# Squared-ReLU MLP: one fused VectorE operation per up unit, squaring on ScalarE, and another order of the first down products

## The diff under test

VectorE now forms max(v, 0) times the norm's factor in one operation from PSUM; ScalarE squares that and rounds the square to the high half; VectorE forms the low half of a unit right after, before it turns to the next unit. TensorE takes the shares of the first two down units in pairs of chunks (chunks 0 and 1 of unit 0, chunks 0 and 1 of unit 1), and then chunks 2 and 3 in turn as before.

```diff
                 for j in range(HID):
-                    vec += [f"scaled{j}", f"squared{j}"] + ([f"lo{j - 1}"] if j else [])
-                vec += [f"lo{HID - 1}"] + [f"sum{m}" for m in range(KC)]
+                    vec += [f"scaled{j}", f"lo{j}"]
+                vec += [f"sum{m}" for m in range(KC)]
                 self.vec = Steps(sem(f"{name}_vec"), vec)
-                self.act = Steps(sem(f"{name}_act"), [f"hi{j}" for j in range(HID)])
+                self.act = Steps(sem(f"{name}_act"), [f"{n}{j}" for j in range(HID) for n in ("squared", "hi")])
...
-                    for k in range(HID):
-                        v.wait(pe, f"lo{k}", g)
-                        for m in range(2):
-                            if k == 0:
-                                v.wait(pe, f"scaled{m + 2}", g)
-                            pe_share(pe, 0, m, k, HID, (h_hi, h_lo), 4 * m + k, k == HID - 1)
+                    for m, k in ((0, 0), (0, 1), (1, 0), (1, 1), (0, 2), (1, 2), (0, 3), (1, 3)):
+                        if m == 0:
+                            v.wait(pe, f"lo{k}", g)
+                        if k == 0:
+                            v.wait(pe, f"scaled{m + 2}", g)
+                        pe_share(pe, 0, m, k, HID, (h_hi, h_lo), 4 * m + k, k == HID - 1)
...
                     v.wait_last(dve, g)
-                    v.done(dve.tensor_tensor(t3(ssq[:]), unit(j % 2), t3(rstd[:]), ALU.mult), f"scaled{j}")
-                    v.wait_last(dve, g)
-                    v.done(dve.scalar_tensor_tensor(sq[:, j % 2], ssq[:], 0.0, ssq[:], ALU.max, ALU.mult),
-                           f"squared{j}")
-                    if j:
-                        self.lo(dve, g, j - 1)
-                self.lo(dve, g, HID - 1)
+                    v.done(dve.scalar_tensor_tensor(t3(ssq[:]), unit(j % 2), 0.0, t3(rstd[:]), ALU.max, ALU.mult),
+                           f"scaled{j}")
+                    self.lo(dve, g, j)
...
                     for j in range(HID):
-                        self.vec.wait(act, f"squared{j}", g)
+                        self.vec.wait(act, f"scaled{j}", g)
+                        self.act.done(act.activation(sq[:, j % 2], ssq[:], ACT.Square), f"squared{j}")
+                        self.act.wait(act, f"squared{j}", g)
                         self.act.done(act.activation(h_hi[:, j], sq[:, j % 2], ACT.Copy), f"hi{j}")
```

## What the kernel has to compute

```python
h = rms_norm(x, p['norm_mlp_pre'][layer])
h = jnp.square(jax.nn.relu(h @ p['w_up'][layer])) @ p['w_down'][layer]
x = x + rms_norm(h, p['norm_mlp_post'][layer])
```

## The kernel as it stood

| what | value |
|---|---|
| time, median of 3 runs | 2878.26 us (2874.91 to 2879.32) |
| profiled execution, its own time | 2878.83 us |
| its span in the trace | 2877.1 us |
| busy: TensorE matmuls, VectorE, ScalarE, GpSimd | 94%, 52%, 20%, 37% |
| MLP stretch 600 to 1200 us: TensorE busy, granted clock | 587.74 us, 1.00 |
| MLP stretch 2200 to 2800 us: TensorE busy, granted clock | 593.48 us, 1.00 |
| VectorE line 673, `scaled`, 64 times, mean | 1258 ns |
| VectorE line 675, `squared`, 64 times, mean | 2209 ns |
| ScalarE line 712, `hi`, 64 times, mean | 1088 ns |
| VectorE line 695, `lo`, 64 times, mean | 3165 ns |

### One profiled run, no edit

How to read it: one execution, slowest core, us unless ns; L and a number is a source line. 1 busy time by engine, 2 the same in 40 slices (tenths; PEclk the granted TensorE clock), 3 DMA queues, 4 the chain that set the end, 5 groups by cost and what they waited for, 6 DMA issues and landing times.

```text
span 2877.1 us, 40626 instructions
## 1 busy us (share of the span) xinstructions
PE 2715.2 (94%) x16567; PEld 2580.3 (90%) x16567; DVE 1487.3 (52%) x1634; ACT 570.5 (20%) x880; POOL 1051.8 (37%) x414
## 2 busy tenths in 40 slices
PE   8979889989999999999999999977999999999997
PEld 6966579889999999999999999966989999999996
DVE  4983653714433444365667666665372344234437
ACT  4001542300000000034333443432130000000002
POOL 2532235476666666530000000010534444443542
PEclk9985799999999999999999999988999999999998
DMA  4332021352322222313111211202101111111111
GB/s 142 104 77 66 1 75 60 130 201 103 117 109 109 109 109 111 144 47 141 68 61 68 74 71 65 87 33 76 52 29 46 44 44 44 44 44 44 47 48 68
DMA packets 88993, 223.82 MB, mean 78 GB/s; under 512 B 22887, under 2 KB 38280, under 8 KB 88728
## 3 DMA queue, kind: packets, MB, share of 16 engines
q1 hardware_dynamic: 69280, 178.82, 17.8%
q10 hardware_dynamic: 19592, 43.32, 4.1%
HBM read 163.34 MB, written 58.74 MB: 77 GB/s over the span
## 4 chain that ended last, share of the span: by engine, by line
PE 63%; DVE 9%; ACT 3%; issue 2%; DMA 0%; POOL 0%; DVEq 0%; SPq 0%; ACTq 0%; POOLq 0%
PE ps L335 42%; PE ps L1708 6%; PE ps L1769 3%; PE ps L344 3%; DVE lev L1835 2%; ACT lev L1962 2%; DVE h_lo L695 2%; PE ps L415 2%; PE ps L448 1%; PE ps L462 1%; DVE ck L1835 1%; DVE ssq L673 1%; DVE cum L1835 1%; PE ps L1809 1%; DVE raw L1835 1%
## 5 line engine op out<-in xcount | busy, mean ns | idle before, releaser
L257 POOL TENSOR_TENSOR w_hi<-w_raw,ones 128x1024 fp32r<-128x1024 f32 x148 | 362.0, 2446 | 1603.1 <-PE ps L1708 653.4
L335 PE MATMUL ps<-a_hi,w_hi 128*128 128x352 f32 x1896 | 613.7, 324 | 11.7 <-POOL w_lo L259 9.3
L335 PE MATMUL ps<-a_hi,w_lo 128*128 128x352 f32 x1896 | 612.0, 323 | 0.0
L335 PE MATMUL ps<-a_lo,w_hi 128*128 128x352 f32 x1896 | 609.7, 322 | 0.0
L259 POOL TENSOR_TENSOR w_lo<-w_raw,w_hi 128x1024 fp32r<-128x1024 f32 x148 | 432.0, 2919 | 11.6
L335 PEld LDWEIGHTS ps<-a_hi,w_hi 128*128 128x128 f32 x1896 | 356.7, 188 | 13.7 <-POOL w_lo L259 5.8
L335 PEld LDWEIGHTS ps<-a_lo,w_hi 128*128 128x128 f32 x1896 | 358.6, 189 | 0.0
L335 PEld LDWEIGHTS ps<-a_hi,w_lo 128*128 128x128 f32 x1896 | 357.3, 188 | 0.0
L335 PE MATMUL ps<-h_hi,w_hi 128*128 128x352 f32 x1056 | 343.9, 326 | 6.1 <-POOL w_lo L259 6.0
L335 PE MATMUL ps<-h_hi,w_lo 128*128 128x352 f32 x1056 | 341.8, 324 | 0.0
L335 PE MATMUL ps<-h_lo,w_hi 128*128 128x352 f32 x1056 | 340.2, 322 | 0.0
(11 more groups left out here) (289 smaller groups left out, 4467.0 us busy)
## 6 DMA issues: line engine op xcount, KB each, us to landing
w_raw<-w SPq DMA_DIRECT2D x156, 512.0 KB, 3.5
p_raw<-w SPq DMA_DIRECT2D x32, 512.0 KB, 4.6
w_hi_scratch<-p_hi SPq DMA_DIRECT2D x32, 512.0 KB, 2.7
w_lo_scratch<-p_lo SPq DMA_DIRECT2D x32, 512.0 KB, 3.5
w_hi<-w_hi_scratch SPq DMA_DIRECT2D x32, 512.0 KB, 3.9
w_lo<-w_lo_scratch SPq DMA_DIRECT2D x32, 512.0 KB, 4.9
x_scratch<-x ACTq DMA_DIRECT2D x16, 528.0 KB, 2.9
x<-x_scratch ACTq DMA_DIRECT2D x16, 528.0 KB, 8.0
```

What stands on the lines that cost most here:

```text
L257: pool.tensor_tensor(hi, whole, bc(ones[:, 0:P], 1, KC), ALU.mult).then_inc(hi_made, 1)
L335: mm = pe.matmul(tiles[:, t], wt[:, b, w], at_[:, k, cols], start=(n == 0 and i == 0), stop=(n == len(ks) - 1 and i == 2))
```

## Timing with the edit

Faster: a run takes 1.1% less time than it did.

The changed kernel took 2846.13 us, the median of 4 runs (2842.96 to 2850.30), and the kernel before 2877.04 us (2874.91 to 2879.32) beside it: a ratio of 0.9886, 95% interval 0.9873 to 0.9899. The medians differ by 30.9 us. The two profiled executions differ by 28.5 us (2878.83 and 2850.30 us); the changed kernel's is the slowest of its four.

What follows compares the result with a forecast made beforehand. The prediction took TensorE to set the time in the two MLPs' sixteen groups, pausing once per group; removing the pauses saves 16 x 1.5 = 24 us (17.5 us by the wait row), giving 2854 us, range 2848 to 2863 us.

Steps and rivals of the forecast that it cites:

- TensorE pauses once a group: In the two MLPs' sixteen groups, TensorE waits for the last low halves before the down products; 1.52 us in one group, should vanish.
- two reasons: On VectorE behind the fourth unit: squaring taken off VectorE, and third low half formed a unit earlier; together they end the pause.
- a risk: Fused product at 2.3 us and low halves held another GpSimd pass of 2.4 us: chain 10.4 us, pause grows 0.3 us, 2883 us.
- the low half's worst case: Low half on VectorE behind the fourth unit: 1.24 to 3.47 us, the longest being 3.47 us.
- The work that remains behind the fourth unit: Product 1.25 us, Square and rounding 1.09 us each, low half 1.24 to 3.47 us: 4.7 to 6.9 us, perhaps 0.3 us hand-overs.
- six shares: On TensorE, the new order puts six shares, 8.7 us, first, and two before it needs the scaling.
- The small wait for the first down sum: On TensorE, the short wait for the first down sum stays, since the last two shares keep their order; no size given.
- the sum: Gain over the sixteen groups of both MLPs: 16 x 1.5 = 24 us, or 17.5 us by the wait row, the lower bound.

## Looking back

### Why the prediction was right in its direction and too small

**What set the time.** The prediction held that TensorE pauses once a group where the down products need the last low halves, and that the change ends that pause. That held, and it is the main cause of the gain. Over the sixteen groups the time from the fourth unit's product to the first down sum fell from 187.6 to 161.3 us, by 26.3 us, where the two MLPs together became 27.7 us shorter; TensorE's 19 waits for a low half, 17.5 us, fell to none. In the group followed in the trace, the low half that it waited for was the third, which was there 6.9 us behind the fourth unit, while TensorE had four shares (nine matmuls each) of together 5.7 us ahead of it.

**Which part of the change did it.** The prediction named two reasons together, the squaring off VectorE and the low half formed a unit earlier. Either is enough without the other, with the new order of shares in place. With the squaring put back on VectorE and the low half at once, the sixteen stretches took 161.1 us; with ScalarE squaring and the low half left a unit late, 159.6 us. The new order of the shares alone did nothing (ratio 1.0003, 187.2 us), and without it the rest of the change kept all but 3.7 us of the 26.3 us. With a squaring of no use added on VectorE in the time in which it waits for ScalarE, they took 161.2 us: in these stretches it was not VectorE's load.

**GpSimd's part, which the prediction saw only as a risk.** It took 3.47 us as the low half's worst case and named as a risk that GpSimd might hold it longer. GpSimd was already a condition of the old pause. In the kernel before, with nothing changed but that GpSimd's split of a weight block behind the fourth unit waits for the fourth low half, the squaring fell from 2.26 to 1.26 us, the pause went, and the sixteen stretches took 165.0 us. "SBUF — State Buffer" of the Trainium skill (section "Who interferes with whom") states that a VectorE instruction with two SBUF inputs and a GpSimd instruction that reads SBUF lock each other out rather than share. The trace agrees: in one group of the kernel before, GpSimd's second pass ends at 2248.72 us, and a low half of 1.24 us counted from there ends at 2249.96 us, where the start and the 3.46 us of the low half give 2249.84 us (2246.38 + 3.46). The fused product, with one input in PSUM, took 1.257 to 1.259 us in all of its 64 executions, beside GpSimd as well.

**The chain after.** The work that remains behind the fourth unit, up to its low half, was forecast at 4.7 to 6.9 us and 0.3 us of hand-overs; in one group it measured 6.03 us, with the product at 1.26, Square and rounding at 1.09 us each, and the low half at 2.49 us. TensorE has six shares ahead of it, forecast at 8.7 us and measured at 8.6 us. The small wait for the first down sum stayed as forecast: 12 waits of TensorE's weight loads for VectorE's sums, 3.5 us before and 3.6 us after.

**The step that failed: the sum, with 16 x 1.5 = 24 us for the pause as the whole gain, and a range whose fast end of 2848 us allowed no more than 30 us.** The pause was taken from one group as 11.67 us less seven shares of 1.45 us, 1.52 us, and that share came from down units later in the group, at 5.80 us for four shares. Just ahead of the stretch TensorE ran faster: the three up units there took 34.31 us, which is 24 shares of 1.43 us, so seven are 10.01 us and the pause was 1.66 us. Over all groups it was 26.3 / 16 = 1.64 us; in the last group of each MLP, which the prediction didn't look at, the stretch shrank by 2.1 us (12.14 to 10.09 us in the first).

What the sum had no term for is the start of the second MLP: from the first unit's product to the fourth's it took 28.60 us before and 27.55 us after. TensorE waits there for GpSimd's split of a weight block, whose second pass runs beside VectorE's squaring. That pass took 3.26 us before and 2.37 us after, and TensorE's wait was 2.06 us and 1.18 us. The two kernels that keep a squaring on VectorE and form the low half at once have 3.24 us and 2.05 us there, so the squaring does it. In the first MLP the first group waits for GpSimd's weights, 11.0 us before and 11.1 us after, and its 100.55 us did not move: what was gained at its start, and the 1.3 us by which its stretch shrank, was given back. So 26.3 us less 1.3 us, and 1.05 us for the start, give 26.0 of the 27.7 us of both MLPs; the other 1.7 us was not followed to a cause.

The pause at its measured size alone would still have given about 2852 us, inside the range, and the profiled execution lies inside it too, at 2850.30 us. The medians differ by 30.9 us, the profiled executions by 28.5 us, of which 1.3 us arose ahead of the MLPs, in code that the change doesn't touch. The remaining 2.4 us are in executions without a trace, and their cause stays open; without them the median would have been 2848.5 us. Executions of the changed kernel lie 7.3 us apart, and a fast end 6 us from the forecast left little room for that beside a term sized 10% too small.

### What to carry to other kernels

Set each wait of the busiest engine against the work that it has ahead of that wait: here the third low half was ready after 6.9 us and the four shares ahead of it took 5.7 us. Three different edits that brought it in earlier each removed the waits for it, or all but 0.3 us of them, and shortened the sixteen stretches by 22.6 to 28.0 us, while the order of the shares alone gained nothing. Where a link of such a chain shows two durations (1.24 and 3.45 us), look for the engine that works beside it: moving that one may shorten the wait nearly as much as shortening the chain, here by 22.6 us against 26.3 us. Size a pause by the pace of its own stretch and over all groups, not by a neighbour's pace in one.

### What the runs showed of the hardware that was not expected

TensorE works 36 matmuls of the MLP (352 columns each, with weights loaded for each) in 5.72, 5.76 or 5.80 us, 158.9 to 161.1 ns each, and keeps to one pace or changes it from group to group; in the second MLP of the changed kernel 30 of the 36 steps of 5.7 to 5.8 us from one down sum to the next took 5.75 to 5.77 us. In the run with the old order of the shares and the rest of the change, steady groups of the first MLP took 92.2 us each and those of the second 93.2 us, with the same instructions and no wait for weights or low halves in them. The granted clock was the same, 1.00, which is the higher of its two levels (2.4 GHz), with TensorE busy throughout:

```profile
640.00:1180.00 540.00, 539.91 (x3375) 536.47 (x3374) 147.56 (x95) 50.06 (x46) 334.68 (x140) 1.00 0.32 119
2200.00:2740.00 540.00, 539.98 (x3338) 536.56 (x3337) 146.77 (x94) 50.10 (x46) 224.21 (x94) 1.00 0.14 45
```

(Stretch and its length in us, then busy us and instructions of TensorE's matmuls, its weight loads, VectorE, ScalarE and GpSimd, granted clock, DMA share and GB/s.) The DMA share differs too, but in the kernel before with GpSimd's split held most groups of both MLPs took 93.2 us, at DMA shares of 0.31 and 0.14. What sets the pace was not tried. By these figures 1 us a group would be up to 16 us an execution, an estimate; that is about half of this change's gain, and more than the 7.3 us by which executions of the changed kernel differ.
